# Extra products of the identity matrix on TensorE between layer 0's last expert and layer 1's convolution

## The edit

Before the first transpose of layer 1, TensorE's queue gets 140 products of the identity into bank 2, and after the transposes of chunks 0, 1 and 2 it gets 10, 4 and 12 more. They wait for no semaphore of their own, and nothing reads what they write. As all of TensorE's work, they run in the order of the queue.

```diff
             def frames_ready(c):
                 pe.wait_ge(xt_a, NC * 2 + c)
                 pe.wait_ge(xt_d, NC * 2 + c)
+            idle_products(2, 140)
             for c in range(3):
                 norm_transpose(2, c)
+                idle_products(2, (10, 4, 12)[c])
             pe.wait_ge(wc_lo_ok, 1)
             frames_ready(3)
```

## The computation

```python
# end of layer 0
hp = hp + hier_moe(rmsnorm(hp, norm_ffn[0]), ...)   # 32 experts, top 2 of one group per frame
# layer 1
def short_conv(xn, w_in, conv_w, w_out, prev):
    z = xn @ w_in                       # 1024 -> 3 * 1024
    bg, cg, h = jnp.split(z, 3, axis=-1)
    u = cg * h
    up = jnp.concatenate([prev, u], axis=1)
    conv = sum(up[:, j:j + T] * conv_w[j] for j in range(3))
    return (bg * conv) @ w_out, up[:, -2:]
mix_p, cp = short_conv(rmsnorm(hp, norm_mix[1]), ...)
```

## Where the time went without the edit

| | |
|---|---|
| median of 3 runs | 1168.28 us (1168.16 to 1169.54) |
| the profiled execution: time / span | 1169.81 us / 1168.1 us |
| TensorE matmul busy (PE) | 1013.1 us, 87% |
| VectorE / ScalarE / GpSimd busy | 389.6 / 307.1 / 189.8 us |
| mean granted TensorE clock | 0.936 of full speed |
| chain that ended last, by engine | PE 64%, DMA 19%, SPq 9%, DVE 5% |

### One profiled run, no edit

The page is one execution under the profiler, slowest core; times in us unless marked ns, Lnnn a source line. Parts: engine busy times, 40 slices in busy tenths (PEclk is TensorE's granted clock), DMA queues, the critical chain, the costliest instruction groups (busy, mean ns, idle before and its releaser), DMA issues.

```text
span 1168.1 us, 20266 instructions
## 1 busy us (share of the span) xinstructions
PE 1013.1 (87%) x8635; PEld 793.4 (68%) x8635; DVE 389.6 (33%) x857; ACT 307.1 (26%) x712; POOL 189.8 (16%) x188
## 2 busy tenths in 40 slices
PE   6999999989998899778775499999998999778880
PEld 5999898965897665444442499999996655444440
DVE  5242464257336211101101755546354111001104
ACT  6254344246223122111112421221131121111110
POOL 7344213120000122122111000000001222122110
PEclk9999998989899999989889599999999999899896
DMA  6432121420744999999996624243677999999966
GB/s 223 96 105 82 38 75 60 111 93 2 248 163 195 360 416 416 417 417 415 417 414 205 213 55 109 55 109 144 181 165 282 405 417 416 416 417 416 415 265 240
DMA packets 114724, 282.81 MB, mean 242 GB/s; under 512 B 22814, under 2 KB 69962, under 8 KB 98216
## 3 DMA queue, kind: packets, MB, share of 16 engines
q1 hardware_dynamic: 104904, 263.63, 60.8%
q0 software_dynamic: 9728, 17.85, 4.1%
HBM read 270.54 MB, written 27.02 MB: 255 GB/s over the span
## 4 chain that ended last, share of the span: by engine, by line
PE 64%; DMA 19%; SPq 9%; DVE 5%; issue 2%; ACT 1%; POOL 1%; DVEq 0%; POOLq 0%; ACTq 0%
DMA w<-in_w_dram 15%; PE banks L1044 13%; PE banks L972 10%; PE banks L677 10%; PE banks L909 9%; PE banks L676 6%; SPq L396 6%; PE banks L983 5%; SPq L399 2%; PE banks L648 1%; PE banks L966 1%; DMA yab<-y_rows 1%; PE banks L870 1%; PE banks L854 1%; PE banks L837 1%
## 5 line engine op out<-in xcount | busy, mean ns | idle before, releaser
L972 PE MATMUL banks<-w,xgT 128*64 128x256 f32 x2048 | 261.6, 416 | 65.5 <-DMA w<-in_w_dram 64.3
L972 PEld LDWEIGHTS banks<-w,xgT 128*64 128x64 f32 x2048 | 162.2, 150 | 172.4 <-DMA w<-in_w_dram 72.7
L1729 DVE TENSOR_TENSOR hh<-banks,sg 128x128 f32<-128x128 f32 x64 | 18.7, 292 | 407.0 <-ACT sg L1290 407.0
L588 POOL DMA_INDIRECT y_rows<-ys,yidx x64 | 63.6, 994 | 381.3 <-ACT ys L1298 379.9
L983 PE MATMUL banks<-w,hT 128*64 128x512 f32 x512 | 116.9, 598 | 0.0
L1044 PE MATMUL banks<-xc_hi,wc_hi 128*128 128x272 f32 x384 | 111.5, 290 | 2.1 <-DVE xc_lo L1369 2.1
L1044 PE MATMUL banks<-xc_hi,wc_lo 128*128 128x272 f32 x384 | 111.7, 291 | 0.0
L1044 PE MATMUL banks<-xc_lo,wc_hi 128*128 128x272 f32 x384 | 111.0, 289 | 0.0
L584 POOL DMA_INDIRECT xr<-x_rows,gidx x32 | 33.4, 1045 | 403.6 <-DVE yidx L1715 385.2
L574 POOL TENSOR_TENSOR wab_lo<-wab,wab_hi 128x512 fp32r<-128x512 f32 x56 | 77.0, 1406 | 131.4 <-ACT wab_hi L1104 130.5
L677 PE MATMUL banks<-wab_hi,xc_hi 128*128 128x256 f32 (+1 forms) x320 | 94.4, 295 | 3.8 <-DVE xp_lo L1369 2.1
(11 more groups left out here) (284 smaller groups left out, 1762.0 us busy)
## 6 DMA issues: line engine op xcount, KB each, us to landing
w<-in_w_dram SPq DMA_DIRECT2D x192, 1024.0 KB, 23.0
wab<-in_w_in_ab_dram SPq DMA_DIRECT2D x13, 1024.0 KB, 5.1
wc<-in_w_in_c_dram SPq DMA_DIRECT2D x24, 512.0 KB, 5.8
yab<-y_rows SPq DMA_DIRECT2D x16, 512.0 KB, 6.7
wo<-in_w_out_ab_dram SPq DMA_DIRECT2D x4, 1024.0 KB, 7.0
x_rows<-XF SPq DMA_DIRECT2D x8, 512.0 KB, 3.5
wo<-in_w_out_c_dram SPq DMA_DIRECT2D x4, 1024.0 KB, 5.9
H<-in_x_prompt_dram SPq DMA_DIRECT2D x4, 512.0 KB, 8.3
```

The costliest lines, as they stand in the source:

```text
L588: pool.indirect_dma_start(y_dram[l][:, :], bass.IndirectOffsetOnAxis(ap=index.bitcast(U32), axis=0), ys[i][:, :], None, bounds_check=4 * T ...
L972: last = pe.matmul(bank[hb][64 * f:64 * f + 64, 0:2 * P].rearrange("p (w j) -> p w j", w=2), xgT[i][:, k, 64 * ab:64 * ab + 64], w13[s][:, ...
```

## Forecast, written ahead of the run

TensorE waits for the first normalised chunk, then the conv fills it, so a later conv start shifts the end. Conv start 11 us later, the 1.4 us saved by fast matmuls lost again: +11 us, 1179.5 us, range 1175.5 to 1183.5.

## On the chip

The kernel now needs 0.83% more time.

With the products the kernel takes 1178.47 us (median of 11 runs, 1174.15 to 1183.22); the kernel before took 1168.82 us beside it (11 runs, 1166.64 to 1173.6). The ratio is 1.0083, 95% interval 1.0069 to 1.0098: 9.7 us slower (8.1 to 11.5). The profiled execution took 1181.3 us with a span of 1179.6 us.

The account below looks back on a forecast made before the run.

Parts of the forecast that it names:

- The price of a product: Products on TensorE: two matmul instructions each, 0.23 us a product at the full clock, so 140 last about 32 us.
- The start and the end: The 140 products ahead of the first transpose: begin about 635, end near 667, twelve or thirteen us after chunk ready.
- The shift passed to the end: First conv matmul near 675.5, 11 us later; VectorE's chunks 3 and 4 also about 11 us, third conv term waits.
- The worth of a warm clock: Transposes and first conv matmuls on TensorE: a warm start at full clock is worth some 3 us.
- The strongest way to the faster side: Ahead of first transpose: 140 products at one instruction each, 16 us, fit the wait; 3 us won, 1165 us; faster 0.04.

## Review

### Why the prediction was right

**The main cause.** The 140 products ahead of the first transpose outlast the wait that they fill, and TensorE takes its queue in order. With 140 of them the first transpose started 12.2 us after its chunk was ready and the kernel was 9.7 us slower (ratio 1.0083, 1.0069 to 1.0098). Cut to 75, with the 26 between the transposes still in place, they ended 1.5 us before the chunk was ready and the time was that of the kernel before (ratio 1.0001, 0.9989 to 1.0014). The 140 without the 26 cost as much as the whole change (ratio 1.009, 1.0068 to 1.0112), the 26 without the 140 nothing that can be measured (0.9994, 0.9978 to 1.0009). The Trainium skill says in "TensorE: Matmul & The Clock Gate", Part 2, that only weight loads are pulled ahead and matmuls stay in program order. The trace agrees: the first transpose begins at 668.10, right behind the last product, though its data had been there since 655.87.

**The price of a product held.** The prediction took 0.23 us for one from 26 of them in a full-clock stretch, since one f32 product is two matmul instructions in the profile. In the change 140 took 31.53 us, 0.225 us each. This count decided the sign: at one instruction each they would have lasted half of that, some 16 us, and ended within the wait, as the 75 did with their 17.02 us.

**The start and the end held.** The products were to begin about 635 and end near 667; they ran from 636.73 to 668.26, and with the 1.55 us by which the last expert ended later in that profile taken off, from 635.2 to 666.7. The first conv matmul was forecast near 675.5 and came at 676.44, 674.9 on the same scale.

**The shift passed to the end, as forecast.** The prediction said that VectorE's sums of chunks 3 and 4, queued behind the low part of chunk 2 (the remainder after the copy `xc_hi`), would carry the delay on and take away what the faster first conv matmuls save. What they hold up is the convolution's third term, the third part of the projection's first block of columns, whose matmuls stand in TensorE's queue behind the transposes of chunks 3 and 4. Counted from the first chunk's norm, the first transpose is 12.17 us later than before, the sums of chunk 3 10.30 us and the third term 10.00 us. About 2 us come back at the transposes, which no longer wait for chunks 1 and 2 and take 1.04 us where the first took 1.97; 0.3 us come back afterwards. From the third term to the end the two profiles take the same (494.7 and 494.6 us), and the medians differ by 9.7 us. The prediction said +11 us, about 1 us too much: it let the sums of chunks 3 and 4 move by 11 us and nothing come back behind them.

**The worth of a warm clock was mis-sized.** The prediction said that TensorE at the full clock from the first transpose on is worth some 3 us, by adding up what ran slowly. With 75 products, where the clock stays at 1.00 from the products' start into the convolution and nothing is late, the stretch from the first norm to the third term was 0.95 us shorter (19.46 us against 20.41); the measured time was 0.2 us longer, with an interval from 1.3 us faster to 1.6 us slower, which leaves room for 1 us but not for 3. In the kernel before, the slow transposes and conv matmuls did lie on the chain that ended last, but VectorE's low parts, sums and norms, which run beside them, take almost as long: with TensorE at the full clock they alone set the stretch, 18.81 of its 19.46 us. The strongest way to the faster side would thus have brought about 1 us, not 3. In the sum itself the saving was counted as lost again, so the forecast total, +11 us, came out close.

### What to carry to other kernels

Work that only fills a wait has a length that must be checked against the wait: price one from an existing row (instructions per product included), multiply, and compare with the time from the queue's start to the moment the data arrive. In an in-order queue most of what is too long is paid on the path (here 10 of 12 us), while too short a piece costs little (75 products, or none, gave the same time). And what a faster engine saves is bounded by the next chain beside it: work out that one too before adding up the gain. Beside a busy VectorE two thirds of the supposed gain did not exist.

### What the runs showed of the hardware

The clock was not the same from kernel to kernel after the same idle time. TensorE was idle for 2.07, 2.09 and 2.08 us ahead of the products in the change, with 75 products and with 140 alone. In the first two the granted clock stayed at 1.00; in the third it fell to 0.50 within 1 us after the products had begun at 630.60, with TensorE busy, and came back some 3 us later. What came ahead differed too: in the first two the clock had already dropped once during the last expert's matmuls (0.66 on average in 625 to 630 of the change, and in 620 to 625 with 75 products), in the third it was 1.00 from 615 to 630. Busy time by stretch of the kernel with 140 alone:

```profile
630.00:631.00 1.00, 0.40 (x3) 0.40 (x4) 0.00 (x0) 0.34 (x1) 0.92 (x1) 1.00 1.20 291
631.00:632.00 1.00, 1.00 (x8) 1.00 (x8) 0.00 (x0) 1.00 (x1) 0.00 (x0) 0.60 1.20 289
632.00:633.00 1.00, 1.00 (x6) 1.00 (x6) 0.00 (x0) 1.00 (x1) 0.00 (x0) 0.50 1.19 290
...
634.00:635.00 1.00, 1.00 (x8) 1.00 (x8) 1.00 (x1) 0.00 (x0) 0.00 (x0) 0.70 1.20 333
635.00:636.00 1.00, 1.00 (x11) 1.00 (x10) 1.00 (x1) 0.00 (x0) 0.00 (x0) 1.00 0.85 253
```

By an estimate that drop lengthened the 140 products by 1.63 us (33.16 us, against 31.53 us in the change). What makes it come in one kernel and not in the others these runs don't tell.
